# Own-head stage of a hybrid recurrence and pooling kernel: first head reordered, scaled queries and the low part of the gated output moved from GpSimd to VectorE

## The chip, the cores and the metric

The kernel runs as one program on the 8 cores of a Trainium2 chip. Each core computes 256 of the 2048 output tokens, and no core waits for another. The metric is the device time of the slowest core in microseconds (us); a change is called faster or slower when it differs from the kernel before by more than 2%.

## The reference, cut to what matters

There are two layers. Layer 0 is a bidirectional gated linear recurrence (HGRN2) with 8 heads of 128 columns, computed in chunks of 64 tokens; layer 1 is a pooling mixer. The change lies in the first one, in the part that computes a core's own tokens:

```python
def gla_forward(q, k, v, log_f, s0):                  # once per direction
    q_c, k_c, v_c = _chunk(q), _chunk(k), _chunk(v)   # chunks of 64 tokens
    b_c = jnp.cumsum(_chunk(log_f), axis=3)
    s_prev, _ = _inter_chunk_states(k_c, v_c, b_c, s0)
    o_inter = jnp.einsum('bhnck,bhnkv->bhncv', q_c * jnp.exp(b_c), s_prev)
    b_mid = b_c[:, :, :, CHUNK // 2 - 1:CHUNK // 2]
    a = jnp.einsum('bhnck,bhnsk->bhncs', q_c * jnp.exp(b_c - b_mid), k_c * jnp.exp(b_mid - b_c))
    a = jnp.where(jnp.tril(jnp.ones((CHUNK, CHUNK), dtype=bool)), a, 0.0)
    o_intra = jnp.einsum('bhncs,bhnsv->bhncv', a, v_c)
    return (o_inter + o_intra).reshape(b, h, t, -1)
...
    o = rmsnorm(o, gnorm_w.reshape(HGRN_HEADS, HGRN_HEAD_DIM))
    o = o.reshape(bsz, t, HGRN_WIDTH).astype(h.dtype) * jax.nn.silu(z)
    return o @ w_out
```

## The kernel before, in words

A first stage, which the change hardly touches, walks over all the other tokens and sums the states that flow into the core's own ones. Then come the **own heads**: a loop over h = 0 to 9, software-pipelined over three heads. Every engine runs its own instruction queue in order, and semaphores tie the queues together; the order inside each queue is written out by hand. After the own heads come the output projection, the residual and the pooling layer.

**Weights** come in panels of [128, 8, 512] float32, four pieces (q = 0 to 3) each. SyncE loads a piece into a raw buffer (`load_piece`), ScalarE rounds it into the high part `w_hi` (`cut_round`, L727, one instruction per piece, `hi_done`), and GpSimd subtracts to get the bfloat16 low part `w_lo` (`cut_rest`, L618 and L620, two instructions per piece, `lo_done`). A raw buffer may be loaded again when its low part is cut. Panel 12 + h holds the weights of head h (two gates, query, output gate), panels 20 and 21 the output projection, panel 22 (`PANEL_PU`) and later the pooling layer. In iteration h the panel 14 + h is cut.

**Iteration h on TensorE**: projection of kind 0 (forward gate); for h >= 2 the output products of head h-2 (L1838, L1845), which need `q2`; for 1 <= h <= 8 the chunk scores of head h-1 (L1858, 8 instructions, semaphore `a_mm`), which need `qd` and `kd`, and the transposes of `kd` (L1864); projection of kind 1 (backward gate); transpose of the normalized output; projection of kind 2 (query); the chunk states of head h-1 (L1892, `u_mm`); projection of kind 3 (output gate z). In iterations 8 and 9 parts of the output projection stand in place of the projections.

**On ScalarE**: norm factors of head h-2 (`out_scale`), sigmoid of z of head h-1 (`gate_z`, L852 to L854), sigmoid of the forward gate (L870 to L872), copy of the transposed keys, its logarithm (L878), the same for the backward gate, two pieces rounded, two small exponentials for `cv` (L909), the two roundings of the gated output `og` (L913, L914, `o_part`), sigmoid of the query, exponentials of `cc` with both signs (L922, L923), two pieces rounded.

**On VectorE**: clamp of z of head h-1 (`ze`, L1356), normalized output `on` (L1362), clamp of the forward gate `ee` (L1349), masks of the scores into `am` (L1370), `zs`, `asum` (L1378), clamp of the backward gate, gated output `og` (L1384), two scans (L1398) with the clamp of the query (L1402) between them, chunk states `w_st` (L1415), `cc` (L1425, two instructions), `qs`, `qd` (L1436, two instructions), two tiny products into `cv` (L1442, L1443), `kd` (L1447).

**On GpSimd**: `kd` = 1 - gate (L641), then a wait for `o_qd` and `o_cv`, the scaled queries `q2` = `qd` times `cv` (L649), for h >= 2 the low part of the gated output `og_lo` (L657), and the eight `cut_rest` instructions of panel 14 + h. Ahead of the loop it clears `am` (L635), and VectorE waits for that (L1338) before its first clamp.

Of the kernel before, what the change touches and what calls it, by code (L numbers as in the profile page):

```python
# [6 lines left out]
FP32 = mybir.dt.float32  # L7
# [7 lines left out]
P = 128  # L15
# [187 lines left out]
for _i in range(len(STREAM)):  # L203
    if _i < NFIRST:
        _slot = (0, 1, 4, 5)[_i % 4]
    else:
        _slot = _i % 2 if _i < RING4_FROM else (_i - RING4_FROM) % 4
    PIECE_TURN.append(sum(x == _slot for x in PIECE_SLOT))
    PIECE_BEFORE.append(max([j for j in range(_i) if PIECE_SLOT[j] == _slot], default=None))
    PIECE_SLOT.append(_slot)  # L210
# [8 lines left out]
def hybrid_program(nc, x_nat, x_turn, w_pan, ada, ada_late, cols, consts, masks, pool_mat, w_grp, fw_row, out):  # L219
    es = ExitStack()  # L220
    with es:
# [136 lines left out]
        def raw(i):  # L358
            r = PIECE_SLOT[i]
            if r >= 4:  # L360
# [7 lines left out]
                   v_out s_done dve_n act_n late_acc late_col late_cols gate_mm gate_row lb_done own_zero  # L368
# [97 lines left out]
        def weight_pieces(t):  # L466

            if t < 4:
                return [(OPEN, q) for q in range(4)] if t == 0 else []
            slot, pos = divmod(t + 1, 8)  # L470
            if slot in range(1, NVAR + 1) and pos < 4:
                return [(2 + 2 * slot + pos // 2, 2 * (pos % 2) + i) for i in range(2)]
            if t in (58, 60, 61, 62):
                n, first = {58: (10, 0), 60: (10, 2), 61: (11, 0), 62: (11, 2)}[t]
                return [(n, first + i) for i in range(2)]
            if t in range(67, 71):
                return [(PANEL_OWN + (t - 67) // 2, 2 * ((t - 67) % 2) + i) for i in range(2)]
            return []
# [6 lines left out]
        def _(sp):  # L485
# [106 lines left out]
            for p in range(2):  # L592
                sp.dma_start(x1[:, p, :], x_nat[(OWN0 + p) * P:(OWN0 + p + 1) * P, :]).then_inc(s[f"x1_in{p}"], 16)
            for n in range(PANEL_OWN + 2, PANEL_PZ):
                load_panel(n)

# [15 lines left out]
        def _(pool):  # L612
# [22 lines left out]
            pool.memset(am[:, :, :, :], 0.0).then_inc(s["own_zero"], 1)  # L635
            for h in range(HEADS + 2):
                if h < HEADS:

                    pool.wait_ge(s["o_sg"], 2 * h + 2)
                    need(pool, "kt_tr", h)  # L640
                    pool.tensor_scalar(kd[:, :, :], ee[:, :, :], -1.0, 1.0, ALU.mult, ALU.add).then_inc(s["o_k"], 1)  # L641
                if h == HEADS:
                    cut_rest(PANEL_PU, 0)
                if h < HEADS:

                    pool.wait_ge(s["o_qd"], h + 1)
                    pool.wait_ge(s["o_cv"], h + 1)
                    need(pool, "o_mm", h - 1)
                    pool.tensor_tensor(q2[:, h % 2, :, :].rearrange("p d (c t) -> p (d c) t", t=CHUNK),  # L649
                                       qd[:, :, :].rearrange("p d (c t) -> p (d c) t", t=CHUNK),  # L650
                                       cv[:, h % 2, :, :].rearrange("p d c -> p (d c)").unsqueeze(2)
                                       .to_broadcast([P, 2 * NCH, CHUNK]), ALU.mult).then_inc(s["o_q2"], 1)
                if 2 <= h < HEADS:

                    pool.wait_ge(s["o_og"], h - 1)
                    pool.wait_ge(s["o_part"], h - 1)
                    pool.tensor_tensor(og_lo[:, h - 2, :], og[:, h % 2, :], og_hi[:, h - 2, :].bitcast(FP32), ALU.subtract  # L657
                                       ).then_inc(s["og_done"], 1)
                for q in {HEADS: (1,), HEADS + 1: (2, 3)}.get(h, range(4)):
                    cut_rest(PANEL_OWN + 2 + min(h, HEADS), q)  # L660
# [23 lines left out]
        def _(act):  # L684
# [196 lines left out]
            for h in range(HEADS + 2):  # L881
# [16 lines left out]
                if h < HEADS:  # L898
                    for q in range(2):
                        cut_round(PANEL_OWN + 2 + h, q)  # L900
# [90 lines left out]
        def _(dve):  # L991
# [11 lines left out]
            def step(ins):  # L1003
                after(mark(ins))
# [333 lines left out]
            dve.wait_ge(s["own_zero"], 1)  # L1338
            dve.wait_ge(s["mask_in"], 16)
            step(dve.tensor_copy(mask[:, :, :], mask_raw[:, :, :]))  # L1340
            for h in range(HEADS + 2):
# [24 lines left out]
                if 1 <= h <= HEADS:  # L1366

                    dve.wait_ge(s["a_mm"], h)
# [17 lines left out]
                if h >= HEADS:  # L1386

                    dve.wait_ge(s["og_done"], h - 2)
                    dve.wait_ge(s["o_og"], h - 1)
                    dve.wait_ge(s["o_part"], h - 1)  # L1390
                    dve.tensor_tensor(og_lo[:, h - 2, :], og[:, h % 2, :], og_hi[:, h - 2, :].bitcast(FP32), ALU.subtract
                                      ).then_inc(s["og_done"], 1)
                if h < HEADS:

                    for d in range(2):
# [3 lines left out]
                        if d == 0:  # L1399
# [18 lines left out]
                if h < HEADS:  # L1418
# [28 lines left out]
                    dve.tensor_tensor(kd[:, :, :], kd[:, :, :], cc[:, :, :], ALU.mult).then_inc(s["o_kd"], 1)  # L1447

# [614 lines left out]
```

## Time and profile before

| | |
|---|---|
| device time, median of 3 runs | 762.11 us (762.11 to 816.96) |
| the profiled execution's own time | 756.93 us |
| its span on the slowest core (core 5) | 755.1 us |
| spans of the other cores | 744.5 to 752.9 us |
| busy on core 5 | TensorE 710.7, VectorE 506.0, ScalarE 422.7, GpSimd 339.6 us |
| granted TensorE clock, mean | 0.986 on core 5, 0.991 to 0.995 on the others |

The own heads lie between 507.4 us (first projection of head 0) and about 640 us of core 5's span. All times below are of core 5, in us from the start of its span. A TensorE instruction is listed from its issue to its modelled end, so neighbours overlap. A VectorE or GpSimd instruction that is held up by the other engine is listed as busy for longer, not as idle.

### The profile page before, as it was taken

To read this page: it belongs to the slowest core of one execution; us is meant where nothing else is said; L and a number is where in the kernel's file an instruction comes from. 1 tells how busy PE (TensorE), PEld (TensorE's weight loads), DVE (VectorE), ACT (ScalarE), POOL (GpSimd) and SP (SyncE) were. 2 spreads that over 40 slices of the span, in tenths; PEclk is the share of its full clock that TensorE was granted. 3 is DMA by queue.
4 is the path that set the end of the run, shared out by engine and by line. 5 is a ranking of instruction groups with operands and counts; after the bars stand their busy time and mean duration, and the time that the engine had idled before them with its cause. 6 is when DMAs were issued, how large, how long until landed. Compare 5 with 4: busy or idle time off the path is not lost.

```text
span 755.1 us, 10970 instructions; the slowest of 8 cores (744.5 to 755.1 us)
## 1 busy us (share of the span) xinstructions
PE 710.7 (94%) x4004; PEld 528.5 (70%) x4004; DVE 506.0 (67%) x824; ACT 422.7 (56%) x808; POOL 339.6 (45%) x263
## 2 busy tenths in 40 slices
PE   4898899999999999989999999997999999989996
PEld 2455576776777767757777676766999988657964
DVE  2565895877959779769789624823577766572564
ACT  2425777475763454434535554536688888574623
POOL 0000266294482001002012363464788878979860
PEclk9999899999999999999999999999899999999999
DMA  7997527154260662632622242055344443586501
GB/s 229 296 293 226 174 87 217 59 171 137 64 215 16 207 196 85 200 134 94 239 86 84 92 148 68 1 143 198 113 140 141 141 134 118 159 248 191 170 1 56
DMA packets 37477, 108.96 MB, mean 144 GB/s; under 512 B 3504, under 2 KB 12976, under 8 KB 37424
## 3 DMA queue, kind: packets, MB, share of 16 engines
q1 hardware_dynamic: 37424, 108.26, 46.1%
q8 instruction: 32, 0.52, 0.3%
q14 instruction: 21, 0.17, 0.1%
HBM read 107.20 MB, written 1.05 MB: 143 GB/s over the span
## 4 chain that ended last, share of the span: by engine, by line
PE 50%; DVE 17%; DMA 12%; POOL 7%; ACT 7%; issue 5%; SPq 0%; DVEq 0%; ACTq 0%; POOLq 0%
PE bank L1564 11%; PE bank L1574 11%; PE bank L1565 11%; DMA raw<-w_pan 6%; DMA raw<-ada_late 5%; POOL w_lo L620 3%; POOL w_lo L618 2%; PE bank L1746 2%; DVE acc L1181 2%; PE bank L1584 2%; PE bank L1585 2%; PE bank L1588 2%; DVE e_t L1269 2%; DVE e_t L1276 1%; PE bank L1632 1%
## 5 line engine op out<-in xcount | busy, mean ns | idle before, releaser
L1564 PE MATMUL bank<-w_hi,h_hi 128*128 128x512 f32 x560 | 233.6, 417 | 3.3 <-ACT w_hi L727 2.2
L1565 PE MATMUL bank<-w_hi,h_lo 128*128 128x512 f32 x560 | 219.7, 392 | 0.0
L627 POOL TENSOR_TENSOR lf_lo<-e_t,lf_hi 128x512 bf16<-128x512 f32 x36 | 52.8, 1467 | 336.8 <-DVE lf_hi L1289 336.8
L727 ACT ACTIVATE w_hi<-raw 128x1024 fp32r<-128x1024 f32 x92 | 95.4, 1052 | 71.4 <-DMA raw<-w_pan 69.1
L1574 PE MATMUL bank<-w_lo,h_bf 128*128 128x512 bf16 x560 | 134.4, 383 | 0.5 <-DVE w_lo L1079 0.5
L1564 PEld LDWEIGHTS bank<-w_hi,h_hi 128*128 128x128 f32 x560 | 106.2, 190 | 32.1 <-issue 3.0
L618 POOL TENSOR_TENSOR w_lo<-raw,w_hi 128x512 bf16<-128x512 f32 x84 | 114.7, 1365 | 23.7 <-ACT w_hi L727 19.3
L1565 PEld LDWEIGHTS bank<-w_hi,h_lo 128*128 128x128 f32 x560 | 106.0, 189 | 22.8 <-issue 0.7
L620 POOL TENSOR_TENSOR w_lo<-raw,w_hi 128x512 bf16<-128x512 f32 x84 | 117.0, 1393 | 0.0
L1574 PEld LDWEIGHTS bank<-w_lo,h_bf 128*128 128x128 bf16 x560 | 53.3, 99 | 58.9 <-issue 7.6
L1584 PE MATMUL bank<-h_hi,w_hi 128*128 128x256 f32 x320 | 83.7, 299 | 1.4 <-ACT v_own L826 0.9
L1585 PE MATMUL bank<-h_lo,w_hi 128*128 128x256 f32 x320 | 79.2, 285 | 0.0
L1584 PEld LDWEIGHTS bank<-h_hi,w_hi 128*128 128x128 f32 x320 | 61.9, 194 | 3.7 <-ACT v_own L826 1.2
L1585 PEld LDWEIGHTS bank<-h_lo,w_hi 128*128 128x128 f32 x320 | 62.0, 194 | 0.3 <-issue 0.2
L795 ACT ACTIVATE k_til<-k_til 128x512 f32<-128x512 f32 x36 | 22.6, 628 | 67.7 <-DVE k_til L1225 67.7
L1181 DVE SCALAR_TENSOR_TENSOR acc<-raw,sil,acc 128x1024 f32<-128x1024 f32 x28 | 41.6, 1487 | 22.0 <-DMA raw<-ada_late 21.3
L710 ACT ACTIVATE xt<-xt,gadd,gmul 128x128 f32<-128x128 f32 x128 | 50.9, 483 | 7.2 <-DVE xt L1045 7.2
L810 ACT ACTIVATE e_t<-g_t 128x512 f32<-128x512 f32 x36 | 22.8, 633 | 44.8 <-DVE g_t L1261 44.8
L1588 PE MATMUL bank<-h_bf,w_lo 128*128 128x256 bf16 x320 | 41.9, 274 | 0.0
L829 ACT ACTIVATE e_t<-e_t 128x512 f32<-128x512 f32 x36 | 22.7, 631 | 34.1 <-DVE e_t L1269 34.1
L1746 PEld LDWEIGHTS bank<-v_sb,k_til 128*128 128x128 f32 x288 | 38.6, 196 | 3.5 <-ACT k_til L795 0.9
L1746 PE MATMUL bank<-v_sb,k_til 128*128 128x128 f32 x288 | 39.0, 279 | 0.4 <-ACT k_til L795 0.4
(228 smaller groups left out, 1209.2 us busy)
## 6 DMA issues: line engine op xcount, KB each, us to landing
raw<-w_pan SPq DMA_DIRECT2D x92, 512.0 KB, 4.3
raw<-ada_late SPq DMA_DIRECT2D x36, 512.0 KB, 4.8
acc<-w_pan SPq DMA_DIRECT2D x20, 512.0 KB, 6.6
xt<-x_turn SPq DMA_DIRECT2D x18, 512.0 KB, 5.1
ada_ring<-ada SPq DMA_DIRECT2D x16, 512.0 KB, 10.3
xnat<-x_nat SPq DMA_DIRECT2D x16, 512.0 KB, 5.6
x<-x_nat SPq DMA_DIRECT2D x2, 512.0 KB, 6.0
wg<-w_grp SPq DMA_DIRECT2D x1, 1024.0 KB, 8.6
```

What stands on the lines that cost most here:

```text
L618: pool.tensor_tensor(w_lo[:, b, 2 * q, :], raw(i)[:, 0:HALF], w_hi[:, b, 2 * q, :].bitcast(FP32), ALU.subtract)
L620: pool.tensor_tensor(w_lo[:, b, 2 * q + 1, :], raw(i)[:, HALF:2 * HALF], w_hi[:, b, 2 * q + 1, :].bitcast(FP32), ALU.subtract).then_inc(s[ ...
L627: pool.tensor_tensor(lf_lo[:, u % 2, :], e_t[:, u % 2, :], lf_hi[:, u % 2, :].bitcast(FP32), ALU.subtract).then_inc(s["f_lo"], 1)
L727: act.activation(w_hi[:, PANEL_BUF[n], 2 * q:2 * q + 2, :], raw(i).rearrange("p (k n) -> p k n", n=HALF), ACT.Copy).then_inc(s["hi_done"], 1)
L1181: dve.scalar_tensor_tensor(a[:, :], raw(i), sil[:, 0, k:k + 1], a[:, :], ALU.mult, ALU.add).then_inc(s["late_acc"], 1)
L1564: pe.matmul(dst, hi[:, k, c], w_hi[:, b, k, :], start=(k == 0), stop=False)
L1565: pe.matmul(dst, lo[:, k, c], w_hi[:, b, k, :], start=False, stop=False)
L1574: ins = pe.matmul(dst, bf[:, k, c], w_lo[:, b, k, :], start=False, stop=(k == KT - 1))
L1584: pe.matmul(dst, w_hi[:, b, k, c], h_hi[:, k, :], start=(k == 0), stop=False)
L1585: pe.matmul(dst, w_hi[:, b, k, c], h_lo[:, k, :], start=False, stop=False)
L1588: ins = pe.matmul(dst, w_lo[:, b, k, c], h_bf[:, k, :], start=False, stop=(k == KT - 1))
L1746: ins = pe.matmul(bank[U0 + half][:, c], k_til[:, u % 2, c], v_sb[:, tile, half * HALF + j * P:half * HALF + (j + 1) * P], start=(first an ...
```

## The change

In all own heads `q2` and, for heads 0 to 5, `og_lo` are computed on VectorE at the end of its iteration, behind `kd`, and no longer on GpSimd. GpSimd has left in an iteration `kd` = 1 - gate and the eight cuts, with no wait between them but that for `hi_done`.

The first own head is reordered: VectorE clears `am` itself and turns the mask into bytes only in iteration 1; the last piece of panel 13 is rounded in iteration 0 behind the gates' logarithms and its low part is cut when `cc` of head 0 is done (`o_c` = 2); all four pieces of panel 14 are rounded at the end of iteration 0, not two of them ahead of the exponentials; the query of head 0 is clamped behind the second scan. The ring of four raw buffers starts with its third buffer, and the loads of `x1` stand behind the loads of panels 14 and 15.

```diff
-        _slot = _i % 2 if _i < RING4_FROM else (_i - RING4_FROM) % 4
+        _slot = _i % 2 if _i < RING4_FROM else (_i - RING4_FROM + 2) % 4
...
-            if t in range(67, 71):
+            if t in range(67, 70):
                 return [(PANEL_OWN + (t - 67) // 2, 2 * ((t - 67) % 2) + i) for i in range(2)]
+            if t == G_HEAD - 1:
+                return [(PANEL_OWN + 1, 2)]
...
-            for p in range(2):
-                sp.dma_start(x1[:, p, :], x_nat[(OWN0 + p) * P:(OWN0 + p + 1) * P, :]).then_inc(s[f"x1_in{p}"], 16)
             for n in range(PANEL_OWN + 2, PANEL_PZ):
                 load_panel(n)
+                if n < PANEL_OWN + 4:
+                    p = n - PANEL_OWN - 2
+                    sp.dma_start(x1[:, p, :], x_nat[(OWN0 + p) * P:(OWN0 + p + 1) * P, :]).then_inc(s[f"x1_in{p}"], 16)
...
@@ GpSimd
-            pool.memset(am[:, :, :, :], 0.0).then_inc(s["own_zero"], 1)
...
+                if h == 0:
+                    pool.wait_ge(s["o_c"], 2)
+                    cut_rest(PANEL_OWN + 1, 3)
...
-                if h < HEADS:
-
-                    pool.wait_ge(s["o_qd"], h + 1)
-                    pool.wait_ge(s["o_cv"], h + 1)
-                    need(pool, "o_mm", h - 1)
-                    pool.tensor_tensor(q2[:, h % 2, :, :]..., qd..., cv..., ALU.mult).then_inc(s["o_q2"], 1)
-                if 2 <= h < HEADS:
-
-                    pool.wait_ge(s["o_og"], h - 1)
-                    pool.wait_ge(s["o_part"], h - 1)
-                    pool.tensor_tensor(og_lo[:, h - 2, :], og[:, h % 2, :], og_hi[:, h - 2, :].bitcast(FP32), ALU.subtract
-                                       ).then_inc(s["og_done"], 1)
...
@@ ScalarE
-                if h < HEADS:
+                if h == 0:
+                    cut_round(PANEL_OWN + 1, 3)
+                elif h < HEADS:
                     for q in range(2):
                         cut_round(PANEL_OWN + 2 + h, q)
...
-                    for q in range(2, 4):
+                    for q in range(0 if h == 0 else 2, 4):
                         cut_round(PANEL_OWN + 2 + h, q)
...
@@ VectorE
-            dve.wait_ge(s["own_zero"], 1)
-            dve.wait_ge(s["mask_in"], 16)
-            step(dve.tensor_copy(mask[:, :, :], mask_raw[:, :, :]))
+            step(dve.memset(am[:, :, :, :], 0.0))
...
+                    if h == 1:
+                        dve.wait_ge(s["mask_in"], 16)
+                        step(dve.tensor_copy(mask[:, :, :], mask_raw[:, :, :]))
...
-                        if d == 0:
+                        if d == (1 if h == 0 else 0):
                             dve.wait_ge(s["grp_done"], g0 + 3)
...
                     dve.tensor_tensor(kd[:, :, :], kd[:, :, :], cc[:, :, :], ALU.mult).then_inc(s["o_kd"], 1)
+
+                    dve.wait_ge(s["o_cv"], h + 1)
+                    need(dve, "o_mm", h - 1)
+                    dve.tensor_tensor(q2[:, h % 2, :, :]..., qd..., cv..., ALU.mult).then_inc(s["o_q2"], 1)
+                if 2 <= h < HEADS:
+                    dve.wait_ge(s["o_part"], h - 1)
+                    dve.tensor_tensor(og_lo[:, h - 2, :], og[:, h % 2, :], og_hi[:, h - 2, :].bitcast(FP32), ALU.subtract
+                                      ).then_inc(s["og_done"], 1)
```

## Rows read from the trace of the kernel before

**Rows 1.** Windows, core 5: length, busy PE, PEld, DVE, ACT, POOL, clock, DMA share.

```profile
529.00:531.00 2.00, 2.00 (x11) 2.00 (x11) 1.41 (x4) 1.86 (x6) 2.00 (x3) 0.50 0.03 8
...
559.90:575.90 16.00, 16.00 (x154) 14.89 (x156) 11.21 (x26) 13.03 (x31) 13.75 (x12) 1.00 0.42 132
```

**Rows 2.** Timeline of TensorE: start, length, line, operation, idle before.

```profile
512.55 1.05 PE L1588 MATMUL bank<-h_bf,w_lo 128*128 128x256 bf16 x8
...
527.50 2.05 PE L1858 MATMUL bank<-qd,kd 128*128 128x128 f32 x8 [3.77 <-DVE kd L1447]
...
560.82 1.16 PE L1858 MATMUL bank<-qd,kd 128*128 128x128 f32 x8
...
576.30 1.16 PE L1858 MATMUL bank<-qd,kd 128*128 128x128 f32 x8
...
608.02 1.13 PE L1858 MATMUL bank<-qd,kd 128*128 128x128 f32 x8 [0.54 <-issue]
```

**Rows 3.** Waits from 480 to 660 us: in total, times, longest.

```profile
ACT w_hi L727 <- DMA raw<-w_pan: 31.2, 17, 6.2
...
DVE mask L1340 <- POOL am L635: 7.7, 1, 7.7
```

**Rows 4.** Timeline of GpSimd, heads 2 and 4.

```profile
558.91 1.37 POOL L649 TENSOR_TENSOR q<-qd,cv 128x512 f32<-128x512 f32 x1 [2.60 <-DVE qd L1436]
560.25 0.73 POOL L657 TENSOR_TENSOR w_hi<-og,w_hi 128x256 fp32r<-128x256 f32 x1
560.93 1.27 POOL L618 TENSOR_TENSOR w_lo<-raw,w_hi 128x512 bf16<-128x512 f32 x1
...
586.61 1.28 POOL L620 TENSOR_TENSOR w_lo<-raw,w_hi 128x512 bf16<-128x512 f32 x1
587.85 0.80 POOL L641 TENSOR_SCALAR kd<-ee 128x512 f32<-128x512 f32 x1
```

**Rows 5.** Timeline of VectorE, heads 0, 2 and 4.

```profile
526.67 0.69 DVE L1447 TENSOR_TENSOR kd<-kd,cc 128x512 f32<-128x512 f32 x1
...
557.62 0.88 DVE L1436 SCALAR_TENSOR_TENSOR qd<-qs,lbc,e 128x256 f32<-128x256 f32 x2 [0.37 <-ACT e L922]
558.42 0.15 DVE L1442 TENSOR_TENSOR cv<-cv,e 128x3 f32<-128x3 f32 x1
...
558.69 0.69 DVE L1447 TENSOR_TENSOR kd<-kd,cc 128x512 f32<-128x512 f32 x1
559.30 0.41 DVE L1356 TENSOR_SCALAR ze<-bank 128x256 f32<-128x256 f32 x1
...
587.00 1.91 DVE L1425 TENSOR_TENSOR cc<-bs 128x256 f32<-128x256 f32 x2
```

**Rows 6.** Timeline of ScalarE: last logarithm of heads 0, 2 and 7; z of head 6.

```profile
521.13 0.60 ACT L878 ACTIVATE bs<-ee,lbc 128x256 f32<-128x256 f32 x1
...
551.79 0.60 ACT L878 ACTIVATE bs<-ee,lbc 128x256 f32<-128x256 f32 x1
...
626.93 0.40 ACT L852 ACTIVATE ze<-ze 128x256 f32<-128x256 f32 x1
...
631.64 0.60 ACT L878 ACTIVATE bs<-ee,lbc 128x256 f32<-128x256 f32 x1
```

**Rows 7.** VectorE, behind the own heads.

```profile
676.82 0.51 DVE L1479 CAST h_hi<-hf 128x512 fp32r<-128x512 f32 x1
677.37 1.68 DVE L1480 TENSOR_TENSOR h_lo<-hf,h_hi 128x512 fp32r<-128x512 f32 x1
```

**Rows 8.** GpSimd, in the same stretch.

```profile
677.01 1.48 POOL L620 TENSOR_TENSOR w_lo<-raw,w_hi 128x512 bf16<-128x512 f32 x1
678.46 1.72 POOL L618 TENSOR_TENSOR w_lo<-raw,w_hi 128x512 bf16<-128x512 f32 x1
```

**Rows 9.** VectorE, an earlier stage: one stretch, and all of the line (min/median/max ns).

```profile
251.08 3.70 DVE L1181 SCALAR_TENSOR_TENSOR acc<-raw,sil,acc 128x1024 f32<-128x1024 f32 x2
...
L1181 DVE SCALAR_TENSOR_TENSOR acc<-raw,sil,acc x28: 1275/1285/2320, 231.4 to 387.0; 128x1024 f32<-128x1024 f32 x28
```

More of the change, by code:

```diff
@@ L367, in hybrid_program @@
                    mod_done split_part split_done f_exp f_clamp f_l1 f_m f_l2 f_lf f_g f_hi f_lo kk kt x_ops u_done carry
-                   v_out s_done dve_n act_n late_acc late_col late_cols gate_mm gate_row lb_done own_zero
+                   v_out s_done dve_n act_n late_acc late_col late_cols gate_mm gate_row lb_done
                    o_clamp o_sg o_lf o_k o_scan o_em o_c o_e1 o_e2 o_cv o_qd o_kd o_q2 q_clamp q_sg
@@ L641, in _ @@
                     pool.tensor_scalar(kd[:, :, :], ee[:, :, :], -1.0, 1.0, ALU.mult, ALU.add).then_inc(s["o_k"], 1)
+                if h == 0:
+                    pool.wait_ge(s["o_c"], 2)
+                    cut_rest(PANEL_OWN + 1, 3)
                 if h == HEADS:
                     cut_rest(PANEL_PU, 0)
-                if h < HEADS:
-                    pool.wait_ge(s["o_qd"], h + 1)
-                    pool.wait_ge(s["o_cv"], h + 1)
-                    need(pool, "o_mm", h - 1)
[L649 to L652, printed above, removed]
-                if 2 <= h < HEADS:
-                    pool.wait_ge(s["o_og"], h - 1)
-                    pool.wait_ge(s["o_part"], h - 1)
-                    pool.tensor_tensor(og_lo[:, h - 2, :], og[:, h % 2, :], og_hi[:, h - 2, :].bitcast(FP32), ALU.subtract
-                                       ).then_inc(s["og_done"], 1)
                 for q in {HEADS: (1,), HEADS + 1: (2, 3)}.get(h, range(4)):
@@ L1386, in _ @@
                 if h >= HEADS:
-                    dve.wait_ge(s["og_done"], h - 2)
-                    dve.wait_ge(s["o_og"], h - 1)
                     dve.wait_ge(s["o_part"], h - 1)
@@ L1447, in _ @@
                     dve.tensor_tensor(kd[:, :, :], kd[:, :, :], cc[:, :, :], ALU.mult).then_inc(s["o_kd"], 1)
+                    dve.wait_ge(s["o_cv"], h + 1)
+                    need(dve, "o_mm", h - 1)
+                    dve.tensor_tensor(q2[:, h % 2, :, :].rearrange("p d (c t) -> p (d c) t", t=CHUNK),
+                                      qd[:, :, :].rearrange("p d (c t) -> p (d c) t", t=CHUNK),
+                                      cv[:, h % 2, :, :].rearrange("p d c -> p (d c)").unsqueeze(2)
+                                      .to_broadcast([P, 2 * NCH, CHUNK]), ALU.mult).then_inc(s["o_q2"], 1)
+                if 2 <= h < HEADS:
+                    dve.wait_ge(s["o_part"], h - 1)
+                    dve.tensor_tensor(og_lo[:, h - 2, :], og[:, h % 2, :], og_hi[:, h - 2, :].bitcast(FP32), ALU.subtract
+                                      ).then_inc(s["og_done"], 1)
             def residual(i, src, gate, tmp, p, half, sem):
```

## The prediction, made before the changed kernel was run

> **What bounds the kernel now.** I read the spans of the cores, then the windows of the own heads, the timeline of each engine there, the waits, and last how VectorE and GpSimd hold each other up. The cores look alike here, so I argue on core 5, the slowest. In head 3 TensorE is busy for all of 16.00 us at the full clock, with VectorE at 11.21, ScalarE at 13.03 and GpSimd at 13.75 [rows 1]. TensorE's scores of one head follow those of the head before after 576.30 - 560.82 = 15.48 us, its own work; later heads begin to wait, by 0.54 us in head 5 [rows 2]. In head 0 it stands idle for 3.77 us before the scores, after which the granted clock is 0.50, the 1.2 GHz level, and the eight score matmuls take 2.05 us, not 1.13 [rows 1, 2].
>
> What makes later heads late is roundabout. GpSimd cuts the weights behind time, so a raw buffer is loaded late, and ScalarE waits for it ahead of the exponentials that `qd` needs: 31.2 us in 17 waits [rows 3]. In head 0 it is plainer: VectorE waits 7.7 us for GpSimd to clear `am` [rows 3].
>
> One more thing decides the case. GpSimd waits 2.60 us for `qd` ahead of `q2` [rows 4]. It therefore cuts nothing while VectorE makes `qd`, `cv` and `kd`, which then take their bare 0.88, 0.15, 0.16 and 0.69 us [rows 5].
>
> **The price of cutting beside VectorE.** In head 4 `cc` starts at 587.00 and its two instructions take 1.91 us. GpSimd's cut ends at 587.89 and its `kd` runs from 587.85 to 588.65 [rows 4, 5]. The first half of `cc` waits for the end of the cut, the second for the end of `kd`: the engines take turns by whole instructions, back-to-back VectorE instructions too. Behind the heads, where GpSimd cuts without pause, a subtraction of the size of `kd` takes 1.68 us, not 0.69 [rows 5, 7], and cuts there start 1.45 us apart with a short VectorE instruction between them, their lengths being 1.48 and 1.72 [rows 8]. So one turn (a cut and a VectorE instruction) costs about 1.45 us with a short one and 1.70 with a long one. The form of `qd` is met once as well: two such instructions take 3.70 us beside GpSimd, against 1.28 each [rows 9], 1.1 over.
>
> This agrees with a rule of the Trainium skill (SBUF — State Buffer, section "Who interferes with whom"): a VectorE instruction with two SBUF inputs and a GpSimd instruction that reads SBUF exclude each other for a whole instruction. `q2`, `og_lo`, `qd`, `cv` and `kd` all have two SBUF inputs. The same skill (GPSIMD Engine Reference, section "When to use GPSIMD") prefers VectorE for elementwise work, GpSimd being some 2 times slower; by that alone the move would gain, and that is the rival "cuts out of the way".
>
> **Part 1, GpSimd is relieved.** It loses `q2` (1.37), `og_lo` (0.73) and the wait for `qd` (2.6) in each head, 4.7 us in all [rows 4]. Buffers come free sooner and ScalarE's waits for loads go. TensorE can gain at most what it waits: from the last logarithm of head 2 (end 552.39) to that of head 7 (end 632.24) are five heads of 15.97 us [rows 6] against its 15.48 [rows 2], so 0.5 us a head.
>
> **Part 2, VectorE takes it over.** Bare cost: `q2` 0.69 (the size of `kd`, [rows 5]), `og_lo` 0.4. These lie behind `kd`, so no score waits for them directly; behind them on VectorE stands the clamp `ze`, for which ScalarE's z, then its gates, wait. Bare, they would be hidden: in head 2 the last logarithm ends at 552.39 and `ze` starts at 559.30 [rows 5, 6], 6.9 later, against the 10.2 that ScalarE's 5.3 us from z to the next last logarithm (626.93 to 632.24) would leave in a period of about 15.5 [rows 2, 6].
>
> **Part 3, the wait that shielded the chain is gone.** Let a be the end of the head's last logarithm. GpSimd has done `kd` by then and gets its first piece at a+1.1, when ScalarE has rounded it (one rounding is about 1.05 us), the second at a+2. So all eight cuts now meet the chain that they avoided. Turn by turn: `cc` twice (2 x 1.45), `qd` twice (2 x 1.5), the first of `cv` (1.3), the second with `kd` (1.7): `kd` ends at a+1.1+2.9+3.0+1.3+1.7 = a+10.0, or at a+11.3 if the second of `cv` needs a turn of its own. Before it was 559.38 - 552.39 = 7.0 [rows 5, 6]. TensorE comes to the scores of head 2 at 560.82 [rows 2], a+8.4, so the cover was 1.4 us and is exceeded by 1.6 to 2.9. There is no pause in which GpSimd runs dry: the third piece is rounded about 2.2 us after `cc`, when the fourth cut has just ended. Then come `q2` (1.7), `og_lo` (1.45) and `ze` (0.4): a+13.5. ScalarE needs from z to the next head's last logarithm 632.24 - 626.93 = 5.3 us [rows 6]. **The period becomes 13.5 + 5.3 = 18.8 us**, set by the ring VectorE, ScalarE, VectorE; TensorE is no longer the bound and idles about 3.3 us a head. Bounds: if two of the eight turns miss VectorE, 16.5; if the clock falls each time, 20.2 (below).
>
> **Part 4, the first head.** VectorE need not wait for `am`: the second gate's projection ends at about 513.6 [rows 2], clamp, three exponentials and logarithm take 0.4, 1.3 and 0.6, so a = 515.9 instead of 521.73 [rows 6], and only one rounding stands in the chain, not two. Bare, `kd` would end at 515.9 + (527.36 - 521.73) - 1.05 = 520.5 [rows 5, 6], before TensorE wants it (four projections of 2.8 us on from about 510.6: 521.8). But GpSimd's cuts start just behind `cc` (about 517.9): `qd` twice, `cv` and `kd` then take 1.5+1.5+1.3+1.7 = 6.0, to 523.9, or 525.2. So TensorE still idles 2 to 3.5 us, and its clock may still fall. The last piece of panel 14 waits for a buffer until that of panel 13 is cut, and ScalarE behind it until about 526. I take 3.5 us earlier for head 1, between 2 and 5. The loads of `x1` move behind 8 pieces; they are wanted 140 us later, so nothing. The mask, made in iteration 1 (0.3 us), is hidden in VectorE's wait for scores. The new turn of the ring costs a load no time.
>
> **The sum**, against the profiled execution (756.93 us, span 755.1). Heads 2 to 7: 5 x (18.8 - 15.97) = +14.2. Head 1 to 2, without `og_lo`: +1.4. `kd` of head 7 at a+10.0, not 7.0, of which 0.5 is covered: +2.5. First head: -3.5. Behind the heads GpSimd is less late, and some VectorE instructions of the residual may run bare: -1. Together +13.6, hence 770.5 in that execution. The median of the runs shown is 762.11, 5.2 above it; on that scale **775.7 us**, 1.8% slower.
>
> **Rivals.** *Cuts out of the way* (0.16): GpSimd's cuts fall into VectorE's waits, the chain stays near a+7, and TensorE's 15.48 us bounds every head. Then 6 x -0.5, the first head's idle time and half clock (-6), and -1: about -10, 752 us. For it: GpSimd's load falls by 4.7 us a head; against it: it has no other work than the cuts, and they are ready exactly then.
>
> *Half met* (0.16): small instructions such as `cv` slip between two cuts and two turns drop out, period about 17: 6 x 1.0 + 1 - 4 - 1 = +2, 764 us.
>
> *The clock falls in every head* (0.13), the slower side: an idle stretch of 3.77 us brought the 1.2 GHz level [rows 1, 2]. If the new 3.3 us a head do so too, scores, transposes and the next projection take some 2.7 us longer, and they lie between `kd` and the next gate: 10.0 or 11.3 + 4.5 + 2.7 + 2.4 = 19.6 to 20.9, say 20.2: 6 x 4.2 + 2.5 - 3 = +25, 787 us. It decides from idle stretches somewhere between 0.54, which left the clock alone, and 3.77.
>
> *The change doesn't do what it says* (0.02): something else starves GpSimd and nothing moves, 762 us.
>
> **How the numbers follow.** The case as reckoned has 0.53, with its own range 768 to 783 (period 17.8 to 19.8). The range for all, 758 to 786, leaves out most of the first rival and half of the clock's. This measurement tells changes of 2% from none, 746.9 and 777.4 us here. Slower by over 2%: 0.22 of the likeliest case and 0.13 of the clock, 0.35. Faster by over 2% needs more than the first rival gives: 0.03. Within: 0.62.
>
> **What would show it.** Right, if the two halves of `qd` and `kd` are listed much longer than 0.88 and 0.69; if the scores come every 18 to 20 us, with TensorE waiting each time for `kd`; if GpSimd's cuts read 1.4 to 1.7 and it idles for some us before its `kd`; if ScalarE waits for `ze` and no longer for loads; if the first scores start at 524 to 525. Wrong, if `qd` and `kd` keep their lengths, or if GpSimd is found idle between `cc` and `kd`.

## The result, and the profile after

The changed kernel takes 765.22 us (median of 20 runs, 761.82 to 818.01), the kernel before 762.38 us beside it (20 runs). The ratio is **1.0099, with a 95% interval of 1.0072 to 1.0126**: about 1% slower, no change by the 2% bound. (Ratios here leave out executions in which one half of the chip ran at a lower clock.) The profiled execution took 765.09 us, its span on the slowest core, core 0, is 763.3 us, 8.2 more than before. All lines of after are of core 0 where no other core is named.

The sentence "it got 1% slower" hides two parts of opposite sign. I split each span at the first projection of head 0, at the scores of head 0 and at those of head 7, and took the mean of the eight cores of the profiled execution:

```
us, mean of 8 cores    until head 0   first head   seven periods   rest    span
before                        503.0        19.59          112.27   114.83   749.7
after                         502.2        16.72          125.22   115.21   759.4
```

The first head is 2.9 us shorter, the seven periods from scores to scores are 12.95 us longer together.

**The chain in VectorE.** The timeline of VectorE in head 4 of after; columns are start, length, line, tiles, and in brackets the idle time before:

```profile
585.99 1.86 DVE L1416 TENSOR_TENSOR cc<-bs 128x256 f32<-128x256 f32 x2
...
588.55 2.17 DVE L1427 SCALAR_TENSOR_TENSOR qd<-qs,lbc,e 128x256 f32<-128x256 f32 x2 [0.36 <-ACT e L914]
590.64 1.22 DVE L1433 TENSOR_TENSOR cv<-cv,e 128x3 f32<-128x3 f32 x1
591.90 1.19 DVE L1434 TENSOR_TENSOR cv<-cv,e 128x3 f32<-128x3 f32 x1
593.01 0.68 DVE L1438 TENSOR_TENSOR kd<-kd,cc 128x512 f32<-128x512 f32 x1
593.61 1.75 DVE L1442 TENSOR_TENSOR q<-qd,cv 128x512 f32<-128x512 f32 x1
595.29 1.49 DVE L1448 TENSOR_TENSOR w_hi<-og,w_hi 128x256 fp32r<-128x256 f32 x1
596.70 0.41 DVE L1346 TENSOR_SCALAR ze<-bank 128x256 f32<-128x256 f32 x1
```

Before, `qd` took 0.88, the first `cv` 0.15 and `kd` 0.69 [rows 5]. A product of three elements per partition now takes 1.22 us, the clearest mark of an instruction that stands and waits. What it waits for is in the timeline of GpSimd, where a cut ends each time:

```profile
588.98 1.47 POOL L623 TENSOR_TENSOR w_lo<-raw,w_hi 128x512 bf16<-128x512 f32 x1
590.39 1.46 POOL L621 TENSOR_TENSOR w_lo<-raw,w_hi 128x512 bf16<-128x512 f32 x1
591.81 1.26 POOL L623 TENSOR_TENSOR w_lo<-raw,w_hi 128x512 bf16<-128x512 f32 x1
593.03 1.79 POOL L621 TENSOR_TENSOR w_lo<-raw,w_hi 128x512 bf16<-128x512 f32 x1
```

The first `cv` ends at 591.86, the cut of 590.39 at 591.85; the second `cv` ends at 593.09, the next cut at 593.07. Then GpSimd waits for VectorE: the cut issued at 593.03, just behind `kd` (593.01), takes 1.79. With the end of the head's last logarithm as a,

```profile
583.22 0.60 ACT L868 ACTIVATE bs<-ee,lbc 128x256 f32<-128x256 f32 x1
...
597.14 0.42 ACT L842 ACTIVATE ze<-ze 128x256 f32<-128x256 f32 x1 [4.24 <-DVE ze L1346]
```

a is 583.82, `kd` ends at a+9.9 and `ze` at a+13.3, and ScalarE has waited 4.24 us for `ze`.

**The waits** between 500 and 660 us (in total, times, longest) say the same for the whole stage:

```profile
POOL kd L643 <- ACT ee L862: 29.5, 7, 5.4
ACT ze L842 <- DVE ze L1346: 24.0, 8, 4.3
...
ACT w_hi L717 <- DMA raw<-w_pan: 5.3, 3, 2.1
```

ScalarE's waits for loads are down to 5.3 us in 3. The 31.2 us of before [rows 3] were counted from 480 us on; between 500 and 660 they are 23.4 us in 15 waits on core 5 of before. In the mean of the cores this same stretch went from 21.8 to 4.3 us, though a longer period alone also gives loads more time to arrive (more under part 1 below). GpSimd now rests 29.5 us ahead of its `kd`, where it helps nobody.

**Windows** by period, from scores to scores (length; busy PE, PEld, DVE, ACT, POOL, each with its instructions; granted clock; DMA share; GB/s):

```profile
539.60:556.60 17.00, 17.00 (x143) 15.89 (x143) 13.02 (x28) 11.98 (x25) 9.84 (x8) 0.90 0.34 103
556.60:575.10 18.50, 15.81 (x144) 14.41 (x143) 16.85 (x29) 14.59 (x38) 14.78 (x12) 1.00 0.43 136
575.10:593.80 18.70, 15.79 (x143) 14.43 (x143) 16.85 (x29) 13.24 (x31) 12.31 (x10) 1.00 0.36 113
593.80:610.80 17.00, 17.00 (x143) 15.90 (x143) 14.56 (x29) 11.88 (x25) 9.55 (x8) 0.90 0.33 103
```

In head 3 of before TensorE was busy for 16.00 of 16.00 us [rows 1]; it now idles 2.7 and 2.9 us in the periods of 18.5 and 18.7. Two periods are only 17.0 long, with TensorE never idle and a granted clock of 0.90. They matter below. The means over the cores, period by period:

```
before  17.12 15.47 15.48 15.65 16.16 16.19 16.19
after   17.81 16.04 18.56 18.47 17.22 18.56 18.55
```

### The profile page after: what moved, and what is told of

It is laid out like the page before. It is cut to its first block and busy times, and to the rows that moved or that the text cites. A ratio compares the mean times of both kernels' runs of the same rounds, so it can differ in the third digit from the quotient of the medians.

```text
span 763.3 us, 10915 instructions; the slowest of 8 cores (756.1 to 763.3 us)
## 1 busy us (share of the span) xinstructions
PE 706.8 (93%) x3957; PEld 525.6 (69%) x4004; DVE 543.5 (71%) x839; ACT 422.1 (55%) x808; POOL 330.3 (43%) x248
## 5 line engine op out<-in xcount | busy, mean ns | idle before, releaser
L621 POOL TENSOR_TENSOR w_lo<-raw,w_hi 128x512 bf16<-128x512 f32 x84 | 118.2, 1407 | 41.7 <-ACT w_hi L717 35.6
L1576 PE MATMUL bank<-w_lo,h_bf 128*128 128x512 bf16 x532 | 127.8, 379 | 2.7 <-DVE w_lo L1071 1.1
L623 POOL TENSOR_TENSOR w_lo<-raw,w_hi 128x512 bf16<-128x512 f32 x84 | 119.9, 1428 | 0.0
## 6 DMA issues: line engine op xcount, KB each, us to landing
ada_ring<-ada SPq DMA_DIRECT2D x16, 512.0 KB, 10.7
```

The lines of the kernel that those rows point to most:

```text
L621: pool.tensor_tensor(w_lo[:, b, 2 * q, :], raw(i)[:, 0:HALF], w_hi[:, b, 2 * q, :].bitcast(FP32), ALU.subtract)
L623: pool.tensor_tensor(w_lo[:, b, 2 * q + 1, :], raw(i)[:, HALF:2 * HALF], w_hi[:, b, 2 * q + 1, :].bitcast(FP32), ALU.subtract).then_inc(s[ ...
L1576: ins = pe.matmul(dst, bf[:, k, c], w_lo[:, b, k, :], start=False, stop=(k == KT - 1))
```

## The experiments

Theory 1 is that of the prediction: GpSimd's cuts, no longer held back by its wait for `qd` and `cv`, take turns by whole instructions with VectorE's steps that have two SBUF inputs, and the lengthened chain drives the ring VectorE, ScalarE, VectorE. "kd at a+x" is the end of `kd` behind the last logarithm. All results, in the manner of the table above; the times are those of one profiled execution of each kernel, the ratios of 3 to 20 executions:

```
                 first head   seven periods    rest    span   ratio to before, 95% interval
before                19.59          112.27   114.8   749.7
after                 16.72          125.22   115.2   759.4   1.0099  1.0072 to 1.0126
move_only             22.21          122.99   114.7   762.6   1.0188  1.0120 to 1.0256
first_only            14.63          112.45   115.0   745.1   0.9946  0.9894 to 0.9999
guard_cv              14.63          110.89   114.4   744.0   0.9925  0.9875 to 0.9975
move_guard            19.60          110.68   114.4   748.7   0.9975  0.9931 to 1.0019
z_first               16.73          120.04   114.5   754.0   1.0044  0.9997 to 1.0091
guard_z               14.63          110.20   114.4   741.9   0.9885  0.9826 to 0.9945
guard_all             14.63          110.04   114.5   741.7   0.9898  0.9820 to 0.9975
memset_cuts           14.63          110.13   114.4   742.6   0.9876  0.9812 to 0.9940
half_cuts             15.65          111.36   114.4   744.3   0.9896  0.9789 to 1.0003
one_read              15.46          109.26   114.4   741.8   0.9847  0.9766 to 0.9928
```

No kernel here is shown to be faster or slower than the one before by more than 2%; the intervals of move_only, half_cuts and one_read, with 3 or 4 executions each, reach beyond it. memset_cuts and one_read leave out the low parts of the weights and only serve to find the cause.

### Each part alone

move_only is the kernel before with `q2` and `og_lo` on VectorE behind `kd`, and nothing of the first head's new order:

```diff
-                if h < HEADS:                    # GpSimd
-                    pool.wait_ge(s["o_qd"], h + 1)
-                    pool.wait_ge(s["o_cv"], h + 1)
-                    ... q2, and og_lo for h >= 2
+                    ... q2, and og_lo for h >= 2     # VectorE, behind kd
```

> The move of q2 and og_lo to VectorE alone, with the old first head. Theory 1: the seven periods take 122 to 128 us, as in the changed kernel, the first head 19 to 22 us, ratio 1.013 to 1.020. Rival (the slowdown comes from the reordered first head, which puts the loads and cuts of panel 14 late and shifts all that follows): the periods go back to 112 to 115 us, ratio 0.998 to 1.004.

first_only is the other part: the new first head, with `q2`, `og_lo` and the two waits left on GpSimd.

```diff
+                if h < HEADS:                    # GpSimd, ahead of the cuts
+                    pool.wait_ge(s["o_qd"], h + 1)
+                    pool.wait_ge(s["o_cv"], h + 1)
+                    ... q2, and og_lo for h >= 2
-                    ... q2, and og_lo for h >= 2     # VectorE
```

> The new first head alone: q2 and og_lo are on GpSimd as in the kernel before. Theory 1: only the cuts of the last piece of panel 13 meet qd, cv and kd of head 0; all other heads are shielded by the wait ahead of q2. First head 14 to 16.7 us instead of 19.6 in the mean of the cores, the seven periods 110 to 113 us as before, ratio 0.992 to 0.998. Rival (the first head's gain is cancelled later because the cuts of panel 14 come later): the first head is short but the periods take 115 us or more, ratio 0.999 to 1.003.

The move alone costs 1.9% (seven periods 10.7 us longer, the first head 2.6), the first head alone gains 0.5%. In the first head of first_only `kd` is not held up, since GpSimd still waits:

```profile
510.88 2.04 DVE L1444 SCALAR_TENSOR_TENSOR qd<-qs,lbc,e 128x256 f32<-128x256 f32 x2
512.84 0.15 DVE L1450 TENSOR_TENSOR cv<-cv,e 128x3 f32<-128x3 f32 x1
...
513.11 0.69 DVE L1455 TENSOR_TENSOR kd<-kd,cc 128x512 f32<-128x512 f32 x1
```

So the reordered first head is worth 5.0 us (19.59 to 14.63), and in the changed kernel the move took 2.1 of them back.

### The wait put back

guard_cv leaves all of the change in place and gives GpSimd its two waits again, now only to keep its cuts out of the way:

```diff
+                if h < HEADS:
+                    pool.wait_ge(s["o_qd"], h + 1)
+                    pool.wait_ge(s["o_cv"], h + 1)
                 for q in {HEADS: (1,), HEADS + 1: (2, 3)}.get(h, range(4)):
                     cut_rest(PANEL_OWN + 2 + min(h, HEADS), q)
```

> The changed kernel, in which GpSimd again waits in each own head for qd and cv of that head before it cuts panel 14 + h. Theory 1 (GpSimd's cuts take turns with VectorE's qd, cv and kd): these go back to 0.88, 0.15 and 0.69 us; q2 and og_lo still meet one cut each, so the ring from z to z is about 7 + 1.7 + 1.45 + 0.4 + 5.3 = 15.9 us and the seven periods from the scores of head 0 to those of head 7 take 109 to 113 us, not 125; first head 14.5 to 16.7. Ratio to the kernel before 0.992 to 0.998. Rival (VectorE has simply too much work with two more instructions): the wait changes nothing or costs, periods stay at 18 to 19 us, ratio 1.008 to 1.02.

Two added waits turn 1% slower into 0.75% faster than the kernel before. From head 1 on `qd` to `kd` have their bare lengths while `q2`, which the waits do not cover, is still held up (VectorE, core 2, then GpSimd):

```profile
579.29 0.88 DVE L1430 SCALAR_TENSOR_TENSOR qd<-qs,lbc,e 128x256 f32<-128x256 f32 x2 [0.37 <-ACT e L917]
580.09 0.16 DVE L1436 TENSOR_TENSOR cv<-cv,e 128x3 f32<-128x3 f32 x1
...
580.36 0.69 DVE L1441 TENSOR_TENSOR kd<-kd,cc 128x512 f32<-128x512 f32 x1
580.97 1.77 DVE L1445 TENSOR_TENSOR q<-qd,cv 128x512 f32<-128x512 f32 x1
```

```profile
580.58 1.61 POOL L621 TENSOR_TENSOR w_lo<-raw,w_hi 128x512 bf16<-128x512 f32 x1 [3.78 <-DVE qd L1430]
```

On this core the seven periods are 15.48 to 16.07 us and TensorE is busy for 15.50 of 15.50 us between 560.0 and 575.5. GpSimd idles 3.78 us ahead of its cuts and nothing is lost by that: the eight cuts still end before its next `kd`.

move_guard is the kernel before with the move and these two waits, with the old first head.

> The kernel before (its old first head) with q2 and og_lo on VectorE and GpSimd's two waits, for qd and cv of the head, kept ahead of its cuts. Theory 1: the wait is what counts, not where q2 and og_lo are made: kd end at 7.0 to 7.5 us behind the last log, seven periods of 15.5 to 16.4 us (110 to 114 in sum), first head 19.6 to 20.5 us as before; ratio to before 0.997 to 1.003. Rival (without the new first head the longer work of VectorE shows): seven periods of 118 or more, ratio 1.006 to 1.012.

Its first head is the old one, 19.60, its seven periods are 110.68: the wait decides whatever the first head looks like. Beside move_only (122.99) the same two lines are worth 12.3 us.

guard_all makes GpSimd wait for `q2` and for the last `og_lo` as well:

```diff
+                if h < HEADS:
+                    pool.wait_ge(s["o_q2"], h + 1)
+                need(pool, "og_done", min(h, HEADS - 1) - 1)
```

> The changed kernel in which GpSimd waits for q2 of this head and for og_lo of the head two before, ahead of its cuts: no cut lies beside any of VectorE's two-operand steps from qd to og_lo. Theory 1: a wait for qd and cv alone is already enough for the path, as q2 and og_lo lie behind kd; the cuts start about 3.5 us later, so they run until about 15 us behind the start of qd, into the next head's cc and kd. Periods 15.5 to 16.5 if the late cuts end ahead of the next cc (sum 109 to 114, ratio 0.990 to 0.997, no better than the wait for qd and cv, at 0.9925); where they run past it, cc and then the whole next head is held up and the periods are 16.5 or more (ratio 0.998 to 1.005). Rival (each meeting costs, so fewer meetings are better): ratio below 0.990.

Here `q2` takes 0.69 and `og_lo` 0.42 us, the bare lengths, and in many heads the cuts run on into the next `cc` (1.92 long, as in [rows 5]). The periods stay at TensorE's 15.48, so the late cuts cost nothing. The ratio of 0.9898 is a hair on the rival's side of 0.990, but its interval holds both expectations and the 0.9925 of guard_cv, so whether guard_all beats guard_cv is open.

### The ring through ze

z_first moves the clamp `ze` ahead of `q2` and `og_lo` on VectorE, with no wait on GpSimd:

```diff
+                    dve.wait_ge(s["grp_done"], g0 + KINDS)
+                    need(dve, "z_out", h)
+                    dve.tensor_scalar(ze[:, :], bank[(g0 + 3) % 3][:, 0:OWN], X_MIN, None, ALU.max
+                                      ).then_inc(s["z_clamp"], 1)
                     dve.wait_ge(s["o_cv"], h + 1)     # q2, og_lo follow
```

> The changed kernel with the clamp of z (ze) of each head put ahead of q2 and og_lo on VectorE, so that ScalarE's z does not wait for them. Theory 1 with the ring as predicted (from ze through ScalarE's z and gates to the last logarithm and back to ze): ze comes 2.8 to 3.2 us earlier, the period falls from 18.6 to 16 to 17.5 us, where the way from kd through the scores and the next projection takes over; ratio 1.000 to 1.006. Rival (kd through TensorE bounds the period already): the period stays within 0.3 us of 18.6, ratio 1.008 to 1.012.

The sum falls by 5.2 us, not by the whole 12.95: with `ze` out of the way the next bound is `kd` itself, still at a+10.1 in a head of the long kind, and the periods alternate between about 18.1 and 16 to 17. So the ring through `ze` set the 18.6 us of the changed kernel, as reckoned, and the held-up chain ahead of `kd` is nearly as bad. These alternating periods also show what the clock does. TensorE's score matmuls, core 0 and then core 1:

```profile
573.26 1.13 PE L1859 MATMUL bank<-qd,kd 128*128 128x128 f32 x8 [2.30 <-issue]
589.19 1.13 PE L1859 MATMUL bank<-qd,kd 128*128 128x128 f32 x8
```

```profile
601.40 1.97 PE L1859 MATMUL bank<-qd,kd 128*128 128x128 f32 x8 [2.30 <-issue]
618.46 1.16 PE L1859 MATMUL bank<-qd,kd 128*128 128x128 f32 x8
```

After the same 2.30 us of idle time, core 0 goes on at the full clock and the next scores follow 15.93 us later, while core 1's scores take 1.97 us instead of 1.13 and the next follow after 17.06. One fall of the clock costs 1.1 us of a period here. The length of the scores alone does not tell it: core 1's scores at 566.31 take 1.13 us after 2.31 us of idle time, the clock falls behind them (0.76 until 568.3, 0.69 until 572.3), and the next scores come 16.98 us later.

guard_z has both, the waits and the early `ze`.

> The changed kernel with GpSimd's waits for qd and cv of the head ahead of its cuts, and with VectorE's ze clamp ahead of q2 and og_lo. Theory 1: the periods are already at TensorE's own 15.5 us with the waits alone; ze three microseconds earlier gives ScalarE slack but no time: seven periods of 108.5 to 111 us, ratio to before 0.989 to 0.996, the same as with the waits alone within the interval. Rival (the loop through ze still sets some periods, among them the first, 15.8 to 19.1 us): the first period falls by 1 us or more, ratio 0.987 to 0.991.

Its periods are 15.48 us on nearly all cores from the second to the sixth (the last is 16.07), the sum 110.20 against 110.89 without the early `ze`; the first period is 16.3 to 16.9 instead of 15.8 to 19.1. That is 0.6 us in the mean (17.11 against 16.52), less than the rival's 1 us, and the ratios can't tell it. That the early `ze` brought it is not shown: in guard_cv the first period is longest on cores 1 and 7 (18.87 and 19.07), and there ScalarE waits 3.2 and 3.4 us for one load, against 1.6 at most on core 2 (15.78).

### What exactly holds VectorE up

The runs so far change when GpSimd cuts. The next three change what it does, while it stays as busy and has no wait. In memset_cuts each half piece of the panels of the own heads is three memsets in place of the subtraction:

```diff
+                        for r in range(2):
+                            cleared[0] += 1
+                            pool.memset(w_lo[:, b, k, :], 0.0).then_inc(s["cleared"], 1)
+                            pool.wait_ge(s["cleared"], cleared[0])
+                        ins = pool.memset(w_lo[:, b, k, :], 0.0)
```

> This kernel is the changed one, except that for the eight panels cut in the own heads GpSimd does not subtract: each half piece is three memsets of its low part, the second and third behind the completion of the one before, so that GpSimd stays busy but reads nothing from SBUF (left out: the low parts of these panels, which are zero). A memset of 128x512 was 0.52 us in the trace of before, so three are about 1.3 to 1.6 us, as long as a cut (1.3 to 1.45 us): a head still holds about 11 us of GpSimd. Theory 1 (VectorE and GpSimd take turns only where both read two operands from SBUF): VectorE's steps have their undisturbed lengths beside GpSimd's work, qd 0.88, cv 0.15 each, kd 0.69, q2 about 1.75, og_lo about 1.5 us; kd ends at about 7 us behind the last log; seven periods of 15.5 to 16.4 us (108.5 to 115), a span about 11 to 16 us below that of the changed kernel, ratio to before 0.990 to 1.000. Rival A (any busy GpSimd holds VectorE up, by writes or the shared port being taken at all): cv stays at 1.2 us and kd ends near 9.9, seven periods of 122 to 126, ratio 1.005 to 1.013. Rival B (the added VectorE steps alone make the head long, through ze): kd at 7 but periods of 17 or more, ratio about 1.004.

VectorE and GpSimd in a head of memset_cuts, core 6:

```profile
583.16 0.88 DVE L1438 SCALAR_TENSOR_TENSOR qd<-qs,lbc,e 128x256 f32<-128x256 f32 x2 [0.16 <-ACT e L925]
583.96 0.16 DVE L1444 TENSOR_TENSOR cv<-cv,e 128x3 f32<-128x3 f32 x1
...
584.23 0.69 DVE L1449 TENSOR_TENSOR kd<-kd,cc 128x512 f32<-128x512 f32 x1
584.84 0.68 DVE L1453 TENSOR_TENSOR q<-qd,cv 128x512 f32<-128x512 f32 x1
585.44 0.42 DVE L1459 TENSOR_TENSOR w_hi<-og,w_hi 128x256 fp32r<-128x256 f32 x1
```

```profile
582.90 1.11 POOL L627 MEMSET w_lo<- 128x512 bf16 x2
584.07 0.52 POOL L629 MEMSET w_lo<- 128x512 bf16 x1
584.53 1.11 POOL L627 MEMSET w_lo<- 128x512 bf16 x2
```

GpSimd is busy through the whole of VectorE's chain, and every step has its bare length, `q2` (0.68, not the 1.75 that I had expected) and `og_lo` too. Seven periods of 110.13: a busy GpSimd is not the cause, and neither is VectorE's added work. By this the rule of the Trainium skill (SBUF — State Buffer, section "Who interferes with whom"), that a VectorE step with two SBUF inputs contends with a GpSimd instruction that reads SBUF and not with one that only writes it, holds in both halves here: 1.22 us against 0.16 for the same `cv`.

In one_read GpSimd reads again, but one input, two instructions a half piece:

```diff
+                        pool.tensor_scalar(w_lo[:, b, 2 * q + k, :], src, 0.0, 0.0, ALU.mult, ALU.add
+                                           ).then_inc(s["cleared"], 1)
+                        ... wait for it, and the same once more
```

> The changed kernel in which GpSimd makes the low parts of the eight panels of the own heads with operations of one input: each half piece is two multiplications of the raw piece by 0, the second behind the completion of the first (left out: the low parts, which become zero). GpSimd's operation of one input on 128x512 (1 - ee) takes 0.62 us in the trace, so two are about 1.3 us, as long as a cut, and GpSimd reads 256 KB of SBUF a step as it does for one of the two inputs of a cut. Theory 1 as the memset run left it (GpSimd must hold the shared way into SBUF only for operations of two inputs): VectorE undisturbed, qd 0.88, cv 0.16, kd 0.69, q2 0.68, periods 15.48, sum 109.5 to 111, ratio to before 0.984 to 0.995. Rival (any read of GpSimd's takes its turn, only a memset doesn't): cv waits for the running instruction, 0.5 to 0.75 us each, kd end 8 to 9 us behind the last log, sum 112 to 122, ratio 0.995 to 1.01.

Theory 1 in the form that I gave it there ("only for operations of two inputs") fell, and the rival's chain is the one that shows (core 0; the last logarithm first, one of GpSimd's instructions last):

```profile
575.19 0.60 ACT L880 ACTIVATE bs<-ee,lbc 128x256 f32<-128x256 f32 x1
...
580.63 1.50 DVE L1439 SCALAR_TENSOR_TENSOR qd<-qs,lbc,e 128x256 f32<-128x256 f32 x2 [0.36 <-ACT e L926]
582.05 0.56 DVE L1445 TENSOR_TENSOR cv<-cv,e 128x3 f32<-128x3 f32 x1
...
583.12 0.68 DVE L1450 TENSOR_TENSOR kd<-kd,cc 128x512 f32<-128x512 f32 x1
```

```profile
582.58 0.61 POOL L626 TENSOR_SCALAR w_lo<-raw 128x512 bf16<-128x512 f32 x1
```

`cv` waits out one GpSimd instruction, which here is 0.61 to 0.67 us long, and `kd` ends at 583.80 = a+8.0 (a = 575.79). One input is enough. But the rival's sum of 112 to 122 is wrong: it is 109.26, with the second to the sixth period at 15.46 to 15.48. A `kd` at a+8.0 is inside the cover, as TensorE comes to the scores at a+8.4 (part 3 of the prediction), and 1 us of delay costs nothing.

half_cuts keeps the real subtraction and cuts it into instructions of half the length:

```diff
+                    for k in range(4):
+                        c = slice(k % 2 * (HALF // 2), (k % 2 + 1) * (HALF // 2))
+                        ins = pool.tensor_tensor(w_lo[:, b, 2 * q + k // 2, c],
+                                                 raw(i)[:, k * (HALF // 2):(k + 1) * (HALF // 2)],
+                                                 w_hi[:, b, 2 * q + k // 2, c].bitcast(FP32), ALU.subtract)
```

> The changed kernel with each cut of the eight panels of the own heads made by two instructions of 128x256 in place of one of 128x512: 16 instructions a head for the same elements, about 0.64 to 0.75 us each by half of the 1.27 us row. Theory 1 (turns go by whole instructions; a step of VectorE with two operands from SBUF waits for the GpSimd instruction that is running): a wait is worth half as much. From 2.17 + 1.22 + 1.19 + 0.68 for qd, cv, cv, kd in the changed kernel it becomes about 1.55 + 0.75 + 0.75 + 0.7, kd ends 8.2 to 9.0 us behind the last log (9.9 there), periods 15.5 to 17.5, sum of seven 112 to 120, ratio to before 0.995 to 1.005. Rival A (VectorE is slowed in proportion to the time or the bytes of GpSimd beside it, whatever the size of an instruction): cv stays near 1.2, kd end near 9.9, sum 124 to 127, ratio 1.007 to 1.013. Rival B (each turn has a fixed price, so more turns cost more): kd end beyond 9.9, sum over 127.

The last logarithm of one head, VectorE's chain in it, and GpSimd in the head before, core 0:

```profile
587.67 0.60 ACT L876 ACTIVATE bs<-ee,lbc 128x256 f32<-128x256 f32 x1
```

```profile
592.74 1.61 DVE L1435 SCALAR_TENSOR_TENSOR qd<-qs,lbc,e 128x256 f32<-128x256 f32 x2
594.28 0.68 DVE L1441 TENSOR_TENSOR cv<-cv,e 128x3 f32<-128x3 f32 x1
...
595.58 0.68 DVE L1446 TENSOR_TENSOR kd<-kd,cc 128x512 f32<-128x512 f32 x1
```

```profile
573.61 13.23 POOL L624 TENSOR_TENSOR w_lo<-raw,w_hi 128x256 bf16<-128x256 f32 x16 [0.96 <-ACT w_hi L725]
```

The same elements are cut, GpSimd is even busy for longer (13.23 us for 16 instructions), and each wait is worth half: `cv` 0.68 instead of 1.22, `kd` at a+8.0 (596.26, a = 588.27) instead of a+9.9. Sum 111.36, just under the 112 to 120 expected, and the ratio, 0.9896, is also better than the 0.995 to 1.005 I had, though its interval reaches 1.0003. So the wait goes with the length of the running instruction, not with the bytes or the share of time. `ze` ends at a+10.3, and with the 5.3 us of ScalarE [rows 6] the ring gives 15.6 to 15.7: the period is 15.70.

## Why the prediction was right, and where it missed

The verdict and the mechanism hold. I forecast 775.7 us within 758 to 786; it is 765.2. Against the profiled execution I had 770.5 and it took 765.1. Several terms were off in both directions and partly cancel, so the total is nearer than its terms. By its steps:

**Bound and shield.** Right. That GpSimd's wait for `qd` was a shield [rows 4] and not just lost time is what guard_cv, first_only and move_guard show, with the wait present and absent on both kinds of first head.

**Part 1, the relief.** Right in kind, but the waits for loads do not simply go. Between 500 and 660 us, in the mean of the cores, they are 21.8 us before and 4.3 after, and part of this is the longer period: with the shield kept and periods of 15.5 us they are 10.4 (guard_cv) and 12.2 (move_guard). The relief is worth little: the periods with the shield and the move sum to 110.7 to 110.9, against 112.3 before, 1.5 us.

**Part 3, turn by turn.** The totals are right to 0.3 us: `kd` at a+10.0, measured a+9.9; `ze` at a+13.5, measured a+13.3; the period 13.5 + 5.3 = 18.8, measured 18.55 to 18.68. So close a fit is in part luck, as the terms inside differ and cancel. `cc` began at a+2.2, not a+1.1, and took 1.86, not 2.9; the two of `qd` took 2.17, not 3.0, behind 0.7 us for `qs` and the exponential that I had left out; and the second `cv` took a turn of its own (1.19), after which `kd` was bare (0.68), where I had one turn of 1.7 for both.

**Not every head.** This step failed: I charged 18.8 us to all five periods from the last logarithm of head 2 to that of head 7 and wrote that "there is no pause in which GpSimd runs dry". There is one, in two heads. In the head of the 17.0 us period from 539.6 on, core 0, VectorE and GpSimd read:

```profile
551.04 2.61 DVE L1416 TENSOR_TENSOR cc<-bs 128x256 f32<-128x256 f32 x2
...
554.35 1.12 DVE L1427 SCALAR_TENSOR_TENSOR qd<-qs,lbc,e 128x256 f32<-128x256 f32 x2 [0.37 <-ACT e L914]
555.39 0.15 DVE L1433 TENSOR_TENSOR cv<-cv,e 128x3 f32<-128x3 f32 x1
...
555.66 0.69 DVE L1438 TENSOR_TENSOR kd<-kd,cc 128x512 f32<-128x512 f32 x1
```

```profile
553.32 1.47 POOL L623 TENSOR_TENSOR w_lo<-raw,w_hi 128x512 bf16<-128x512 f32 x1
555.86 1.63 POOL L621 TENSOR_TENSOR w_lo<-raw,w_hi 128x512 bf16<-128x512 f32 x1 [1.06 <-ACT w_hi L717]
```

The chain closes a gate on itself. VectorE had waited 1.61 us for the query of TensorE (0.71 in head 4), so `cc` came at a+3.1, not a+2.2, and met two whole turns (2.61 us). The exponentials wait for `cc`, the third rounding of ScalarE waits behind the exponentials, and GpSimd's fifth cut waits for that rounding. In this pause of 1.06 us the second half of `qd`, `cv`, `cv` and `kd` go through bare. The same happens at 609.60. So from head 3 on a good head follows one or two bad ones, on every core. That the late query and this pause make the rhythm is read from the timelines and was not tried. The clock does not make it: on core 2 of z_first, which shows the same pause of 1.07 us, the periods alternate 15.92, 18.24, 15.92, 18.22 with the clock at 1.00 throughout. Taken from last logarithm to last logarithm, in the mean of the cores, the five periods took 16.98, 18.67, 18.44, 17.14 and 18.67 us, 89.9 together and not 94.0. Before they took 79.7, so they grew by 10.2 and not by 14.2. It is the largest part of the miss.

**The other terms of the sum**, in the same means. From head 1 to head 2 I had +1.4 and it is +2.6 (15.31 to 17.94). For head 7 I had +2.5 and it is +1.3: I had taken its `kd` at a+7.0 from head 2, but its scores already began at a+8.6 before, and begin at a+9.9 now. Head 0 itself starts 0.8 us earlier (502.2 against 503.0), for which I had nothing. With the first head (-4.0) and the tail (+0.4), both below, this makes the 9.7 us by which the mean span grew, against my 13.6.

The rival "half met" described such heads, but with small instructions slipping between the cuts, and not as two whole heads out of seven.

**The clock.** The rival had it fall in every head, at +25 us. Idle stretches of 2.2 to 2.9 us come in most heads of after. In some the clock falls and in some not, and the trace shows no rule for it: of these two scores of core 0

```profile
539.56 1.64 PE L1860 MATMUL bank<-qd,kd 128*128 128x128 f32 x8 [2.87 <-issue]
...
575.12 1.13 PE L1860 MATMUL bank<-qd,kd 128*128 128x128 f32 x8 [2.26 <-issue]
```

only the first is slow, and on cores 2 and 5 the scores after the same idle stretch of head 1 run at the full clock: there the second period is 15.45, on core 0 it is 17.03 with the clock at 0.90 (windows above). The price is bounded by the head after it, which is one of the good ones: it becomes 17.0 instead of 15.5 to 15.9. A falling clock was thus worth 1 to 1.6 us a time, and not 1.4 on top of 18.8 in each head.

**The first head.** Right in kind, near in size: I took 3.5 us (2 to 5) for head 1. Behind the first projection the scores of head 0 come 2.9 us earlier and the last logarithm of head 1 comes 4.0 earlier (24.25 against 28.30). `kd` of head 0 ends 8.0 us behind the last logarithm, as I had it (523.9 - 515.9); its second `cv` did take a turn.

**The tail.** Wrong, by 1.4 us: I had -1, it is +0.4. The cause stays open. The kernels with periods near 15.5 us have a rest of 114.4 to 114.5, but z_first with periods of 17 has 114.5 too, and first_only with 16 has 115.0, so the length of the heads does not explain it.

## What to carry to other kernels

Before you move work off an engine, ask what its waits were keeping it from doing. A wait that a listing shows as idle time may be all that separates two engines that take turns, and if so keep the wait when the work behind it goes (two lines here, 1.0099 against 0.9925 of the time before). And where two engines must meet, the length of the other engine's instruction is the price of each meeting, even of one with three elements.

The best versions that came out of this are guard_z (0.9885, 0.9826 to 0.9945) and guard_all (0.9898, 0.9820 to 0.9975). Both beat the kernel before and the changed one, by 1 to 2%; their intervals overlap with each other and with that of guard_cv. half_cuts needs no wait and has 0.9896, but its interval reaches 1.0003. Shorter cuts together with the wait were not tried.

## What the runs showed of the hardware

- A VectorE instruction with two SBUF inputs waits for the whole running GpSimd instruction that reads SBUF, with one input (0.56 us for `cv`) or two (1.22 beside cuts of 128x512, 0.68 beside cuts of 128x256), and back-to-back VectorE instructions each do so. Beside memsets of GpSimd it waits for nothing (0.16). VectorE's clamps, which take their one input from PSUM, kept their 0.41 us beside any cut (`ze` at 596.70, above).
- For the full clock there was no sharp length of idle time in these traces: 2.30 us of it before the scores left the clock at 1.00 on core 0 of z_first and was followed by a fall on core 1 (0.52 in the next 2.0 us), and 2.87 us did both as well in the changed kernel. One such fall cost 1.1 to 1.6 us of a period.
- A 128x512 cut as two of 128x256 costs GpSimd little: 16 in 13.23 us, 0.83 each, against 1.26 to 1.79 for whole ones beside the same work.
